# Balancing the rows that partitions 64 apart read from the second expert table

### Which function is being tuned?

```python
idx = jnp.take_along_axis(i1, a, axis=-1) * N_KEYS + jnp.take_along_axis(i2, bsel, axis=-1)
gate = jax.nn.softmax(sc.astype(jnp.float32), axis=-1).astype(xn.dtype)
...
    u = jnp.take(expert_u, ib, axis=0)
    act = jax.nn.gelu(jnp.einsum('td,thkd->thk', xb, u), approximate=False)
    vv = jnp.take(expert_v, ib, axis=0)
    return jnp.einsum('thk,thkd->td', gb * act, vv)
...
x = x + peer_ffn(...)
return rmsnorm(x, norm_final_g)
```

### What was edited?

Partitions p and p + 64 become partners. Ahead of the reading of `expert_v`, each learns through a matmul with a permuted identity (`partner`) which picks of the other are unused. Where exactly one of the two would read a row at pick k, the two take turns in reading it, and the one that reads it does so with the other's index. The weights that belong to such a row are parted from the rest (`part_spread`) and moved to the partner by a second matmul (`even_out`). VectorE makes this in `share_with_partner`, between `unused` and `v_idx`. For the second group the experts are worked out once for all 16 picks, and not in two halves. The reciprocal of the last norm is issued ahead of the wait for the sum.

```diff
-        ident = sb("ident", [P, P])[:, :]
+        ident_twice = sb("ident_twice", [P, P + P // 2])
+        ident, partner = ident_twice[:, 0:P], ident_twice[:, P // 2:]
...
+                def partners(g, values):
+                    return nc.tensor.matmul(ps[:, PARTNER_BANKS[g], 0:values.shape[-1]], partner, values, start=True, stop=True)
+
+                def swap_unused(g):
+                    pe.wait_ge(unused_known, g + 1)
+                    partners(g, unused).then_inc(partner_known, 1)
+
+                def even_out(g):
+                    pe.wait_ge(parted, g + 1)
+                    nc.tensor.matmul(ps[:, SPREAD_BANKS[g], :], ident, spread[:, g, :, :].rearrange("p k t -> p (k t)"),
+                                     start=True, stop=False, skip_group_check=True)
+                    nc.tensor.matmul(ps[:, SPREAD_BANKS[g], :], partner, going.rearrange("p k t -> p (k t)"),
+                                     start=False, stop=True, skip_group_check=True).then_inc(evened, 1)
...
                 pe.wait_ge(names_copied, 8)
+                pe.wait_ge(constants, 4)
+                partners(0, idx_f[:, :, :].rearrange("p g k -> p (g k)")).then_inc(partner_known, 1)
                 count_sharers(0, True, True)
                 pe.wait_ge(beyond_ready, 1)
                 count_sharers(1, True, False)
+                swap_unused(0)
                 main_part(0, True, False)
                 shared_part(0, False, True).then_inc(mixed, 1)
                 shared_part(1, True, False)
                 count_sharers(2, False, True)
+                even_out(0)
 
                 for g in range(2):
                     pe.wait_ge(spread_ready, g + 1)
                     for k in range(TOPK):
                         if g == 0 and k == HALF:
+                            swap_unused(1)
+                        if g == 0 and k == HALF + 2:
                             shared_part(2, False, False)
                             main_part(1, False, True).then_inc(mixed, 1)
+                        if g == 0 and k == HALF + 5:
+                            even_out(1)
...
-                    act.wait_ge(mixed, g + 1)
+                    if g == 0:
+                        act.wait_ge(mixed, 1)
+                        routes(2)
+                    act.wait_ge(evened, g + 1)
                     nc.scalar.activation(spread[:, g, :, :].rearrange("p k t -> p (k t)"), ps[:, SPREAD_BANKS[g], :], ACT.Copy)\
                         .then_inc(spread_ready, 1)
-                    if g == 0:
-                        routes(2)
...
+                    dve.wait_ge(rooted, 1)
+                    nc.vector.reciprocal(INV, ROOT)
                     dve.wait_ge(summed_up, 2)
                     chain(nc.vector.tensor_scalar(MS, ps[:, 7, 0:1], 1.0 / D, EPS, ALU.mult, ALU.add))
-                    dve.wait_ge(rooted, 1)
-                    chain(nc.vector.reciprocal(INV, ROOT))
...
-                    experts_of(g, 0)
+                    if g == 0:
+                        experts_of(g, slice(0, HALF), 1)
                     chain(next8(by_pair))
-                    experts_of(g, 1)
+                    if g == 0:
+                        experts_of(g, slice(HALF, TOPK), 1)
+                    else:
+                        experts_of(g, slice(0, TOPK), 2)
...
+                def choose_sides():
+
+                    dve.wait_ge(spots_known, 1)
...
+                    chain(nc.vector.tensor_tensor(SIDE, one_of_two[:, 0:1], one_of_two[:, 1:2], ALU.not_equal))
+
+                def know_partners():
+
+                    dve.wait_ge(partner_known, 1)
+                    nc.vector.scalar_tensor_tensor(out=to_partner.rearrange("p g k -> p (g k)"),
+                                                   in0=ps[:, PARTNER_BANKS[0], 0:2 * TOPK], scalar=float(NK * NK),
+                                                   in1=idx_f[:, :, :].rearrange("p g k -> p (g k)"),
+                                                   op0=ALU.subtract, op1=ALU.subtract)
+
+                def share_with_partner(g):
+
+                    dve.wait_ge(partner_known, g + 2)
+                    chain(nc.vector.tensor_tensor(one_of_two, ps[:, PARTNER_BANKS[g], 0:TOPK], unused, ALU.not_equal))
+                    chain(nc.vector.tensor_scalar(flip, one_of_two, -2.0, 1.0, ALU.mult, ALU.add))
+                    chain(nc.vector.tensor_tensor_scan(turn, flip, one_of_two, 0.0, ALU.mult, ALU.add))
+                    chain(nc.vector.scalar_tensor_tensor(out=here, in0=turn, scalar=SIDE, in1=one_of_two,
+                                                         op0=ALU.is_equal, op1=ALU.mult))
+                    nc.vector.scalar_tensor_tensor(out=come, in0=unused, scalar=0.0, in1=here, op0=ALU.is_gt, op1=ALU.mult)
+                    chain(nc.vector.tensor_tensor(go, one_of_two, here, ALU.subtract))
+                    nc.vector.tensor_tensor(come, come, to_partner[:, g, :], ALU.mult)
+                    chain(nc.vector.scalar_tensor_tensor(out=go, in0=unused, scalar=0.0, in1=go, op0=ALU.is_equal, op1=ALU.mult))
+                    chain(nc.vector.scalar_tensor_tensor(out=own_index, in0=go, scalar=float(NK * NK), in1=own_index,
+                                                         op0=ALU.mult, op1=ALU.add))
+                    nc.vector.tensor_tensor(v_idx[:, g, :], own_index, come, ALU.add).then_inc(v_idx_ready, 1)
+                    nc.vector.tensor_scalar(stay, go, -1.0, 1.0, ALU.mult, ALU.add)
+
+                def part_spread(g):
+
+                    dve.wait_ge(mixed, g + 1)
+                    mixed_spread = ps[:, SPREAD_BANKS[g], :].rearrange("p (k t) -> p k t", t=OWN)
+                    nc.vector.tensor_tensor(spread[:, g, :, :], mixed_spread,
+                                            stay.unsqueeze(2).broadcast_to([P, TOPK, OWN]), ALU.mult)
+                    nc.vector.tensor_tensor(going, mixed_spread, go.unsqueeze(2).broadcast_to([P, TOPK, OWN]), ALU.mult)\
+                        .then_inc(parted, 1)
+
                 def weigh(g):
...
-                    chain(nc.vector.scalar_tensor_tensor(out=unused, in0=kept, scalar=0.0, in1=beyond[:, g, :],
-                                                         op0=ALU.is_equal, op1=ALU.mult))
-                    nc.vector.tensor_tensor(v_idx[:, g, :], unused, idx[:, g, :], ALU.add).then_inc(v_idx_ready, 1)
+                    nc.vector.scalar_tensor_tensor(out=unused, in0=kept, scalar=0.0, in1=beyond[:, g, :],
+                                                   op0=ALU.is_equal, op1=ALU.mult).then_inc(unused_known, 1)
                     nc.vector.tensor_tensor(spread[:, g, :, :], kept.unsqueeze(2).broadcast_to([P, TOPK, OWN]),
                                             same_token[:, 0:OWN].unsqueeze(1).broadcast_to([P, TOPK, OWN]), ALU.mult)\
                         .then_inc(main_ready, 1)
+                    dve.wait_ge(unused_known, g + 1)
+                    nc.vector.tensor_tensor(own_index, unused, idx_f[:, g, :], ALU.add)
+                    share_with_partner(g)
                     for i in lists:
                         give_shares(i)
...
+                choose_sides()
                 find_shares(0)
...
+                know_partners()
                 look_beyond(0)
                 for k in range(12, TOPK):
                     dot(0, k)
                 dot(1, 0)
                 weigh(0)
-                for k in range(1, 12):
+                for k in range(1, 9):
+                    dot(1, k)
+                part_spread(0)
+                for k in range(9, 12):
                     dot(1, k)
                 look_beyond(1)
                 for k in range(12, TOPK):
                     dot(1, k)
                 weigh(1)
+                part_spread(1)
```

More of the change, by code:

```diff
@@ L54 @@
 COUNT_BANK = 6
+PARTNER_BANKS = (7, 5)
 SPREAD_BANKS = (5, 7)
@@ L118, in hybrid_layer @@
         SQ, MS, ROOT, INV, TMP, WARM, EPS_COL, TOKEN_AHEAD = (col(16 + i) for i in range(8))
+        SIDE = col(24)
         area = x_nat[:, :, :].rearrange("p a d -> p (a d)")
@@ L144, in hybrid_layer @@
         beyond = pairs(TOPK)
+        match_rows = match.rearrange("p s k a -> p (s k) a")
+        to_partner = match_rows[:, 0:2, :]
+        one_of_two, flip, turn, here, come, go, stay, own_index = (match_rows[:, 2 + i, :] for i in range(8))
+        going = G[:, 2 * BLOCK:3 * BLOCK].rearrange("p (k t) -> p k t", t=OWN)
         per_share = lambda: after_window(SHARES * TOPK).rearrange("p (r k) -> p r k", k=TOPK)
@@ L203, in hybrid_layer @@
             sem("spots_known"), sem("counted"), sem("beyond_ready"), sem("apart_ready"))
+        unused_known, partner_known, parted, evened = (
+            sem("unused_known"), sem("partner_known"), sem("parted"), sem("evened"))
         y_sum_done, y_root_done, out_ready = (
@@ L265, in _ @@
                                    pattern=[[-1, P]], channel_multiplier=1).then_inc(constants, 1)
+                pool.wait_ge(constants, 3)
```

(17 more changed lines are left out.)

### What did one profiled run look like?

The page is one execution under the profiler, slowest core; times in us unless marked ns, Lnnn a source line. Parts: engine busy times, 40 slices in busy tenths (PEclk is TensorE's granted clock), DMA queues, the critical chain, the costliest instruction groups (busy, mean ns, idle before and its releaser), DMA issues.

```text
span 467.4 us, 4793 instructions; the slowest of 8 cores (459.9 to 467.4 us)
## 1 busy us (share of the span) xinstructions
PE 280.7 (60%) x1726; PEld 115.3 (25%) x1726; DVE 150.9 (32%) x313; ACT 57.0 (12%) x98; POOL 67.1 (14%) x75
## 2 busy tenths in 40 slices
PE   0499879666956566666657674374004754776564
PEld 0296344112822121100022233161001320110001
DVE  0323111000400000000020075779999999500001
ACT  2421210000001000200000003024041140010000
POOL 2100000000000000000000022235413244564000
PEclk9999899999975655555557569557757785897777
DMA  7999999999999999999999999999999999999981
GB/s 216 337 341 341 339 341 341 351 294 346 334 348 342 345 350 323 329 341 347 340 355 339 339 326 330 344 341 342 345 341 332 332 334 332 347 341 330 318 283 43
DMA packets 22639, 152.39 MB, mean 326 GB/s; under 512 B 3736, under 2 KB 3992, under 8 KB 4124
## 3 DMA queue, kind: packets, MB, share of 16 engines
q1 hardware_dynamic: 13104, 94.51, 59.6%
q0 software_dynamic: 9216, 57.12, 36.0%
q10 hardware_dynamic: 296, 0.45, 0.4%
HBM read 161.80 MB, written 0.26 MB: 347 GB/s over the span
## 4 chain that ended last, share of the span: by engine, by line
DMA 30%; SPq 29%; DVE 15%; issue 15%; PE 8%; ACT 2%; DVEq 1%; another core or an unknown queue 0%; POOLq 0%; ACTq 0%
SPq L252 29%; DMA ring<-weights 15%; DMA ring<-expert_v,v_idx 12%; DVE xnT L887 4%; PE ps L350 3%; DVE x_nat L895 3%; DMA x_nat<-x_window 3%; PE ps L315 2%; PE ps L340 1%; PE ps L543 1%; PE ps L491 1%; DVE x_nat L822 0%; DVE x_nat L834 0%; DVE x_nat L828 0%; ACT x_nat L567 0%
## 5 line engine op out<-in xcount | busy, mean ns | idle before, releaser
L315 PE MATMUL ps<-ring,xnT 128*32 128x256 f32 (+1 forms) x512 | 67.3, 553 | 32.1 <-DMA ring<-weights 32.1
L887 DVE SCALAR_TENSOR_TENSOR xnT<-ring,ps 128x2048 f32<-128x2048 f32 x32 | 71.2, 2282 | 0.2 <-DVE x_nat L878 0.2
L543 PE MATMUL ps<-ring,x_nat 128*32 128x512 f32 x256 | 44.5, 784 | 28.1 <-DMA ring<-expert_v,v_idx 26.7
L287 POOL DMA_INDIRECT ring<-expert_u,idx x32 | 30.1, 942 | 208.0 <-PE ps L315 152.1
L315 PEld LDWEIGHTS ps<-ring,xnT 128*32 128x32 f32 (+1 forms) x512 | 23.9, 139 | 75.3 <-issue 72.6
L443 PE MATMUL ps<-ring,mixT 128*32 128x512 f32 x128 | 31.0, 1057 | 17.5 <-DMA ring<-weights 15.9
L296 POOL DMA_INDIRECT ring<-expert_v,v_idx x32 | 31.6, 987 | 33.3 <-DVE xnT L887 22.5
L315 PE MATMUL ps<-ring,work 128*32 128x256 f32 x256 | 23.8, 519 | 15.4 <-DMA ring<-weights 15.3
L543 PEld LDWEIGHTS ps<-ring,x_nat 128*32 128x32 f32 x256 | 6.9, 122 | 65.5 <-issue 65.5
L521 PE MATMUL ps<-work,rows 128*128 128x512 f32 x8 | 5.4, 838 | 25.4 <-DVE x_nat L931 25.4
L985 DVE TENSOR_TENSOR work<-ps,g_final 128x512 f32<-128x512 f32 x1 | 0.7, 692 | 57.1 <-ACT work L666 57.1
(11 more groups left out here) (221 smaller groups left out, 264.9 us busy)
## 6 DMA issues: line engine op xcount, KB each, us to landing
ring<-weights SPq DMA_DIRECT2D x88, 1024.0 KB, 33.3
x_nat<-x_window SPq DMA_DIRECT2D x2, 1024.0 KB, 10.1
ring<-expert_u,idx POOLq DMA_INDIRECT x32, 21.4
ring<-expert_v,v_idx POOLq DMA_INDIRECT x32, 24.0
smalls<-small ACTq DMA_DIRECT2D x1, 297.5 KB, 8.6
out<-work SPq DMA_DIRECT2D x1, 128.0 KB, 1.8
out<-work ACTq DMA_DIRECT2D x1, 128.0 KB, 1.8
sxT<-gains ACTq DMA_DIRECT2D x1, 18.0 KB
```

Of the source, the lines that this page charges most:

```text
L287: pool.indirect_dma_start(ring[:, slot(n), :], None, expert_u, bass.IndirectOffsetOnAxis(ap=idx[:, g, k:k + 1], axis=0))\
L315: last = nc.tensor.matmul(ps[g * rows_of:(g + 1) * rows_of, bank, 0:width], lhs(k, g), w[:, kk * 1024 + g * width:kk * 1024 + (g + 1) * wi ...
L543: last = nc.tensor.matmul(ps[b * OWN:(b + 1) * OWN, 4, :], spread[:, g, k, :], v[:, b * BLOCK:(b + 1) * BLOCK], start=False, stop=g == 1 a ...
L887: nc.vector.scalar_tensor_tensor(out=products[k % 2], in0=u, scalar=1.0, in1=x_rep, op0=ALU.mult, op1=ALU.mult, accum_out=dots[:, g, k:k + ...
```

### How fast was the old version?

| what | value |
|---|---|
| time, median of 3 runs | 467.81 us (467.31 to 467.93) |
| profiled execution, its own time | 468.92 us |
| its span on the slowest core (core 6) | 467.4 us |
| spans of cores 0 to 7 | 460.7, 459.9, 461.3, 463.2, 463.4, 466.8, 467.4, 464.4 us |
| busy on core 6: PE, PEld, DVE, ACT, POOL | 280.7, 115.3, 150.9, 57.0, 67.1 us |
| indirect reads of `expert_v`, median from issue to landing | 24.0 us |
| moved by the GpSimd queue (`expert_u` and `expert_v`) | 57.12 MB in 9,216 packets |
| mean DMA rate over the span | 326 GB/s |

### Did it help?

Run time stayed within half a per cent, down by 0.39%.

The changed kernel took 466.46 us (median of 10 executions, 464.94 to 466.78) beside 468.16 us for the kernel before, run next to it: ratio 0.9961, 95% interval 0.9947 to 0.9974. It is faster, by 0.39%, about half of the 0.77% that was forecast. Run again later it took 465.62 us beside 467.30 us, ratio 0.9972 (0.9959 to 0.9985).

A forecast was written before the change was run, and what follows sets the result against it. The prediction took the last stage's wait for unevenly spread second-table rows as the bound: 467.8 - 3.9 (evening) - 0.2 (reciprocal) + 0.5 (light engines running dry) = 464.2 us, range 460.8 to 467.8.

The forecast's parts named there:

- The stream of rows bounds the end, and most engines run out before a few others: Last stage, second table: DMA engines 0.96 busy until 450 us, then 0.66 and 0.18; TensorE's last tile waits until 460.4 us.
- The whole tail of 6.4 us: End of the row stream: work left after 445 us, spread evenly, would end near 454 us, 6.4 us sooner.
- Pairs take about 60% of the unevenness: Row stream's tail: evening only within pairs gains about 60% of 6.4 us, some 3.9 us; heavy partitions may have heavy partners.
- The forecast's other side: Rival at the row stream: partners equally loaded or sharing an engine, later indices leave queue short; about 470 us; slower: chance 0.14.
- The slowest core of the one profile stands for the kernel: Unspoken in the forecast: the tail until 460.4 us, read from one profiled core, was taken off the kernel's 467.8 us.
- Engines that are left keep their rate: Row stream after 445 us: busy shares 0.96 + 0.66 + 0.18 of 5 us added up as 9.0 us of all engines.
- The added steps hide behind queued transfers: Before the second group's rows: issues 8 to 10 us later, mostly hidden; 0.5 us charged for light engines that run dry.
- some 4 us forecast ahead of each set of indices: Before each set of indices: about ten small VectorE operations, near 3 us, and one swap matmul, an estimated 1 us.
- The reordered reciprocal gives 0.2 us: Kernel's tail: the reordered reciprocal may give 0.2 us more.

### Why the change gave half of what was forecast

The forecast was 464.2 us, 3.6 us under the kernel before: 3.9 us from evening and 0.2 us from the reciprocal, less 0.5 us for the added work. Measured was a gain of 1.7 us (466.46 for 468.16 us). The main cause of the measured gain is the one that was forecast: evening the rows between partners shortens the tail of the stream of expert rows on the cores where some DMA engines had most to bring. With every added step in place but no row moved, the kernel took 467.06 us; with the rows moved, 465.62 us beside it, 1.44 us less by the medians, 1.25 us by the means (95% interval 0.3 to 2.2) and 0.9 us by the ratios to the kernel before (0.9972 and 0.9991). Core 5, most often the slowest one before, took 465.3 us on average before, 464.7 us with no row moved and 462.3 us with the change.

- *The stream of rows bounds the end, and most engines run out before a few others.* Right. A fixed pattern that gave one half of the partitions more rows than the other was 2.1 us slower than an even pattern with as many rows (468.80 for 466.74 us). On every core of every profile the last tile ended 1.5 to 2.7 us behind the last row, so TensorE's own backlog is a small part.
- *The whole tail of 6.4 us, from the point at which an evenly shared stream would end to TensorE's last tile, is unevenness of rows.* This is the step that failed. With a pattern that gives every partition the same number of rows, TensorE's last tile on cores 5 and 6 still ended 4.6 us (3.3 to 6.6) behind the point at which the bytes left would be in at the full rate. With the kernel's own rows it was 6.7 us (4.8 to 8.6). Some 2 us of the tail came from the uneven rows, not 6.4; the rest was there with equal rows too. About 1.5 us of the rest lie between the end of the last row's transfer and the end of TensorE's last tile (459.95 and 461.48 us on core 6 before). The other 3 us are engines that finish apart: with equal rows, core 5 had one engine's worth of work (share 0.06, 25 GB/s) from 455 to 458 us. What makes engines with equal work finish apart isn't shown by any run.
- *Pairs take about 60% of the unevenness.* Wrong in the other direction, as far as the few profiles tell: with the change the tail was 4.9 us (4.0 to 5.7), not to be told from the even pattern's 4.6 us. The term of 3.9 us, 60% of 6.4, was the wrong one; about 1.9 us (6.7 less 4.9) on the two cores with the most rows is what it measured. The forecast's other side, that partners share an engine and nothing is evened, is ruled out: with more rows for partitions 0 to 63, half of the engines worked on alone for about 6 us (share 0.52).
- *The slowest core of the one profile stands for the kernel.* The forecast read its tail from core 6 of an execution in which that core took 467.4 us. Over 29 later executions, core 6 took 464.4 us on average in the kernel before, and core 5 was the slowest in 13 of them, core 6 in 6. The time is the slowest of eight cores, and the evening does little for cores that had no tail to lose: core 0 took 462.5 us with the change and 462.4 us without moved rows. That 1.9 us on two cores become about 1 us of the time fits this, but was not shown by itself.
- *Engines that are left keep their rate.* An unspoken part of the same step: the forecast added up busy shares. With half of the engines left, each moved 26 GB/s, against 21 GB/s when all ran. Rows left to a few engines come in faster than the busy shares say, and evening wins less: by its bytes, the stream of core 6 before would have ended at 454.6 us if evenly shared, not at 454.0 us, so this part is 0.6 us. The Trainium skill's page "DMA: Bandwidth & Descriptors", section "Where 436 GB/s comes from", has about 358 GB/s as the limit of a core's share of HBM, under the 435 GB/s of the 16 ports through which the engines reach the on-chip memory SBUF; the trace's 333 GB/s with all engines busy lies under that limit, and the higher rate of each engine that is left agrees with it. The same page of the Trainium skill, section "The descriptor swizzle", puts partitions 0 to 63 on one half of the engines and 64 to 127 on the other; the share of 0.52 in the run with more rows for partitions 0 to 63 agrees.
- *The added steps hide behind queued transfers, at a charge of 0.5 us for light engines that run dry.* Right in the main, but not free everywhere. On core 6 the indices of the second group came 8.0 us later and the last rows were issued 5.3 us later, and the engines stayed busy (0.96 or more from 380 to 450 us). With all added steps and no moved rows the ratio to the kernel before was 0.9992 and 0.9991, and an even pattern took 466.74 us with the added steps and 467.35 us without. But with the kernel's own rows some cores did run dry between 410 and 420 us: with no row moved, core 6 had a share of 0.79 from 410 to 415 us, and in the slowest of 13 executions of the change, core 0 had a share of 0.56 and 195 GB/s from 415 to 420 us, where no core fell under 0.96 in the kernel before. No run prices this by itself. Of the some 4 us forecast ahead of each set of indices, 1 us was an estimate for the swap through TensorE that no row backed; for the second group on core 6 all the steps together, swap included, took 3.2 us.
- *The reordered reciprocal gives 0.2 us.* Right: the chain behind the last sum went from 2.06 to 1.83 us. Whether the merged search for experts gives anything was not run by itself; together with the reciprocal and the added steps it comes to the 0.1% by which the kernel without moved rows lies under before, with intervals that hold 1.

What stays open is why engines with equal rows still finish some us apart, and why core 0 took 1.4 us longer than before in both kernels with the added work; that its queue ran dry between 415 and 420 us in one profile is a lead, not a proof.

### What carries over to other kernels?

A falling DMA share at the end of a stream is not all imbalance: measure the floor with an exactly even pattern before pricing what evening can give. When the time is the slowest of several cores, one profiled execution shows one draw of each core; take the spans of several executions before a term of a sum is read from the slowest core of one. Work that sits ahead of a full queue can grow by several us without a price as long as the engines stay busy throughout; look for that on every core, for here the core that was read stayed busy while others ran dry.

### What did the runs show of the hardware?

With all 16 engines busy a core brought 333 GB/s, 21 GB/s for one engine; with half of them left, 26 GB/s for one. So a stream loses less by engines that run out early than their idle share says: at a share of 0.52 it still moved 216 GB/s, 0.65 of the full rate. With equal rows for every partition, the share of core 6 still fell over some 5 us (0.97, then 0.49, then 0.01 in stretches of 5 us). From the end of the last row's transfer to the end of the matmuls that use it, it took 1.5 to 1.6 us on most cores. And a core's span scatters by 0.9 to 2.5 us (standard deviation) from execution to execution of one kernel, so that the slowest core of one profile is a draw: core 6 took 467.4 us in the first and 464.4 us on average over 29.
